# Transposes and a sum moved from VectorE to TensorE in the delta-rule solve of a streaming encoder layer

## The chip, the cores and the metric

One Trainium2 chip, one core. The metric is the device time of one execution in microseconds (us); lower is better. Engines: TensorE (PE in the profile; PEld is its weight load), VectorE (DVE), ScalarE (ACT), GpSimd (POOL), SyncE (SP, which issues the DMAs).

## The reference

One layer of a streaming encoder, on a prompt of 2048 positions and on 8 running streams of 16 positions (the sample). D_MODEL is 1024, d_ff 2816, all in float32. What matters here is group B of the mixing, a gated DeltaNet with 4 heads of 128:

```python
p = rms_norm(x, norm1) @ w_in                  # 3080 columns: u, v_A, q, k, v_B, z, beta, a
y_a = rms_norm(gelu(u) * (W_s gelu(v) + b_s))  # group A, blocks of 128 positions
q, k, v = silu(causal_conv(q, k, v)); q, k = l2norm(q), l2norm(k)
M = beta * (k k^T) * dec_strict                # strictly lower, per head
T = M + I
u, w = solve(T, [v * beta, k * beta * exp(bcum)])
delta = u - w S;  o = q_dec S + attn delta;  S = g_last S + k_dec^T delta
y_b = rms_norm(o, gdn_norm) * silu(z)
x = x + concat(y_a, y_b) @ w_o
x = x + (silu(h2 @ w_gate) * (h2 @ w_up)) @ w_down     # h2 = rms_norm(x, norm2)
```

The kernel takes chunks of 128 positions for the prompt, so the solve is one with a unit lower triangular 128x128 matrix per head and tile.

## The kernel before

It has three phases, one behind the other: the sample's mixing, the prompt's mixing (prompt_phase, the only one that the change touches) and the output phase (residual, feed-forward network, final norm).

**prompt_phase.** 16 tiles of 128 positions, four heads at a time: most operands are 128 partitions by 4x128 columns. Two streams of work are woven together on every engine, in an order that is written out by hand.

One is the filler, the input projection. It goes by items: 128 columns of w_in for four tiles at a time, 25 items for each group of four (MACRO) tiles, then 24 items of the output projection. An item is 24 matmuls of 128x512 on TensorE (L2252 to L2254: high and low parts of both operands, three products), cut into four quarters of six. ScalarE and VectorE split its weights (L1721, L1941) two items ahead, ScalarE takes the finished item out of PSUM (L1741, L1744, L1747; two banks, so item n waits for the copy of item n - 2), VectorE does the convolution taps (L1973) or, for the output projection, adds the residual (L2003, L2007).

The other is the mixing of tile t. A slot is one tile's turn: 25 quarters. `upto(t, n)` on an engine means: first do all the quarters below number n of this slot. So `upto(t, 9)` and then level_lx(0) puts level 0 behind quarter 8 on TensorE. Slots run from t = -4; the first four have filler only.

**The solve.** The inverse of T is built by doubling blocks, in six levels (LV = 6, l = 0 to 5). X and its transpose XT are both kept. VectorE builds XT = I - mt * link (L2091, L2094) and turns it into X (L2097). At level l TensorE multiplies lt and the even halves of X (level_lx, L2386, 128x64 a head), ScalarE copies the product LX out (L1850), TensorE multiplies by XT (L2400), and VectorE subtracts the result from X (L2121). The transpose XT has to follow. At the first four levels (l < SMALL = 4) X is block-diagonal with blocks of at most 32, and VectorE turns all of X block by block (L2124). At levels 4 and 5 TensorE forms a second product for XT (L2406), and VectorE subtracts it (L2129). GpSimd forms the lt of each level (L1707).

**Around the solve.** The PSUM bank gb4 (heads[4]) holds, in this order in a tile: the keys by the state (keys_state, L2414), the sums for group A's norm, the sums for the norm of o. For the last, ScalarE forms sq_o, the squares of o, from PSUM (L1869), and earlier sq_q, the squares of q scaled by eps * DK * DV (L1844); VectorE adds them (sum_squares, L2169) and TensorE sums over partitions with a matrix of ones (output_norm, L2445: one float32 product of 128x512, which the trace records as two passes). ScalarE then takes the root (L1806, L1808), switches its table, and does SiLU and GELU for the next tile (L1792, L1796, L1799, L1802) before it comes back to the filler.

Each engine works its instructions off in order. A float32 product is recorded as two passes, a transpose as one.

Of the kernel before, what the change touches and what calls it, by code (L numbers as in the profile page):

```python
# [6 lines left out]
P = 128  # L7
# [7 lines left out]
H_B = 4  # L15
DK = DV = 128
D_B = H_B * DV
CONV_W = 4
EPS = 1e-6
# [1326 lines left out]
def prompt_phase(nc, sh, region, a):  # L1346
# [6 lines left out]
    LV = LEVELS_OF[P]  # L1353
    SMALL = 4
    NI = len(ORDER)
# [26 lines left out]
    with nc.cleanup_on_exit(), ExitStack() as ctx:  # L1382
# [47 lines left out]
        sq_o = X  # L1430
        r = sb("r", [P, H_B, P])
        o_norm = ya
        wsT = sb("wsT", [P, G_A, P])
        bs = sb("bs", [P, G_A, P])
        eps_o = sb("eps_o", [P, 1])
        ws_in = kq_eb[:, 1]

        def bank(name):
# [17 lines left out]
            kk_pe qk_pe v_turned v_rows_ready sq_q_ready k_dec_ready mt_ready attn_ready  # L1456
            xt_neg xt_ready x_ready lt_ready lx_pe lx_ready xlx_pe xlxT_pe x_new xT_new lx_zeroed
            sa_pe ya_bias ya_mul sq_a_ready sq_a_hi_ready sq_a_lo_ready ssa_pe ln_a ra_ready ya_ready
            ks_pe rest_ready delta_pe delta_ready o_pe s_pe s_ready sq_o_ready sq_sum_ready sso_pe ln_o ro_ready
            o_norm_ready y_ready y_stored s_stored rows_stored mask_step  # L1460
# [220 lines left out]
        def _(pool):  # L1681
# [12 lines left out]

            step(pool.memset(halo[:], 0.0))
            step(pool.memset(eps_o[:], EPS * EPS * DK))
            for t_, pat, mul, op in ((sh["upto"], [[1, P]], -1, ALU.is_ge), (sh["after"], [[-1, P]], 1, ALU.is_gt)):
# [14 lines left out]
        def _(act):  # L1712
# [128 lines left out]
            def query_squares(t):  # L1841
                act.wait_ge(s["silu_ready"], t + 1)
                past(act, s["sso_pe"], t)
                act.activation(sq_q[:], rc[:, t % 2, 4:8], ACT.Square, scale=math.sqrt(EPS * DK * DV)).then_inc(s["sq_q_ready"], 1)  # L1844

# [29 lines left out]
            def slot(t):  # L1875
                j = (t + MACRO) // MACRO
                if t >= 0:
                    upto(t, 4)
                    key_norms(t)
                    upto(t, 5)  # L1880
                    scaled_values(t)
                    query_squares(t)
                if (t + MACRO) % MACRO == 1 and j < MACROS:
                    upto(t, 8)
                    gates_raw(j)
                    upto(t, 9)
                    gates_of(j)
# [49 lines left out]
        def _(dve):  # L1937
# [140 lines left out]
            def products(t):  # L2078
# [15 lines left out]
                dve.tensor_tensor(XT[:], XT[:], over_heads(sh["ident"][:]), ALU.add).then_inc(s["xt_ready"], 1)  # L2094
                dve.wait_ge(s["xt_ready"], t + 1)
                past(dve, s["sso_pe"], t)
                dve.transpose(flat(X[:]), flat(XT[:])).then_inc(s["x_ready"], 1)  # L2097

# [14 lines left out]
            def level(l, t):  # L2113
                if l < LV - 1:
# [6 lines left out]
                    dve.tensor_tensor(even, even, half_bank(gb[1], l), ALU.subtract).then_inc(s["x_new"], 1)  # L2121
                if l < SMALL:
                    dve.wait_ge(s["x_new"], t * (LV - 1) + l + 1)
                    dve.transpose(flat(XT[:]), flat(X[:])).then_inc(s["xT_new"], 1)  # L2124
                    return
                dve.wait_ge(s["xlxT_pe"], t * (LV - SMALL) + l - SMALL + 1)
                dve.wait_ge(s["xT_new"], levels(t, l - 1))
                odd = halves(XT[:], l, 1)
# [28 lines left out]
            def state(t):  # L2157
# [6 lines left out]
                last.then_inc(s["s_ready"], 1)  # L2164

            def sum_squares(t):
                dve.wait_ge(s["sq_o_ready"], t + 1)
                dve.wait_ge(s["sq_q_ready"], t + 1)
                dve.tensor_tensor(sq_o[:], sq_o[:], sq_q[:], ALU.add).then_inc(s["sq_sum_ready"], 1)  # L2169

# [8 lines left out]
            def slot(t):  # L2179
# [33 lines left out]
                if t >= 0:  # L2213
                    sum_squares(t)
                    state(t)
# [34 lines left out]
        def _(pe):  # L2250
# [111 lines left out]
            def keys_queries(t):  # L2362
# [3 lines left out]
                last.then_inc(s["qk_pe"], 1)  # L2366

            def gmlp(t):
                pe.wait_ge(s["va_ready"], t + 1)
                pe.wait_ge(s["attn_ready"], t + 1)  # L2370
                for c in range(G_A):
                    last = pe.matmul(heads[3][:, c], va[:, c], wsT[:, c], start=True, stop=True)
                last.then_inc(s["sa_pe"], 1)
# [16 lines left out]
            def level_xlx(l, t):  # L2390
# [5 lines left out]
                if l < LV - 1:  # L2396
# [5 lines left out]
                    last.then_inc(s["xlx_pe"], 1)  # L2402
                if l < SMALL:
                    return
                for h_ in range(H_B):
# [4 lines left out]
            def keys_state(t):  # L2410
                pe.wait_ge(s["kq_eb_ready"], t + 1)
                past(pe, s["ln_o"], t)
                for h_ in range(H_B):
# [8 lines left out]
            def solve(t):  # L2422
                pe.wait_ge(s["rest_ready"], t + 1)
                pe.wait_ge(s["xT_new"], levels(t, LV - 1))
                for h_ in range(H_B):
# [15 lines left out]

            def output_norm(t):
                pe.wait_ge(s["ln_a"], t + 1)
                pe.wait_ge(s["sq_sum_ready"], t + 1)
                pe.matmul(gb[4][:], sh["ones"][:], flat(sq_o[:]), start=True, stop=True).then_inc(s["sso_pe"], 1)  # L2445

            def slot(t):
# [9 lines left out]
                if (t + MACRO) % MACRO == 1 and j < MACROS:  # L2457
                    upto(t, 6)
                    turn_gates(j)
                upto(t, 9)  # L2460
                if (t + MACRO) % MACRO == 1 and j < MACROS:
# [683 lines left out]
```

## Time and profile before

| | |
|---|---|
| median of 3 runs | 3024.29 us (3023.98 to 3024.64) |
| the profiled execution | 3024.29 us |
| its span, first to last instruction | 3022.6 us |
| TensorE busy | 2848.0 us, 94% |
| VectorE busy | 1467.2 us, 49% |
| ScalarE busy | 980.2 us, 32% |
| prompt tiles, 325 to 1376 us | 1051 us |
| output phase, 1386 us to the end | 1636 us |
| mean granted TensorE clock | 0.969 of 2.4 GHz |

Matmuls are pipelined and their recorded ends overlap, so the busy time of TensorE is no measure of its work; the distance from the start of one to the start of a later one is. "idle before" is the time that an engine waited ahead of an instruction, with the instruction that ended the wait; "issue" stands where the profile shows none.

### The profile page before, as it was taken

What the parts mean: (1) busy time and instruction counts of PE and PEld (TensorE: products, weight loads), DVE (VectorE), ACT (ScalarE), POOL (GpSimd) and SP (SyncE); (2) the same over time, 40 slices, a digit from 0 to 9 for tenths busy, and PEclk for the clock granted to TensorE, in tenths of its full rate; (3) what the DMA queues carried; (4) which work ended last, traced back from release to release, by engine and by line L of the source; (5) the groups of instructions that cost most, each with busy time, mean ns of one, the idle gap of its engine ahead of it and who ended that gap; (6) DMA issues with size and microseconds to landing.
All of it is one profiled execution on the core that took longest, in us unless ns stands there. A gap on an engine that the chain in (4) does not pass through costs nothing.

```text
span 3022.6 us, 39819 instructions
## 1 busy us (share of the span) xinstructions
PE 2848.0 (94%) x15948; PEld 2574.9 (85%) x15948; DVE 1467.2 (49%) x2057; ACT 980.2 (32%) x1624; POOL 172.5 (6%) x155
## 2 busy tenths in 40 slices
PE   7689989989999998887999999999999999999998
PEld 6568878778878877776999999999999989999998
DVE  3355667656665754654333334543434354433444
ACT  3133445444454443543212121411111133222222
POOL 1100111111111111110000000000000000000000
PEclk9689999999999999998999999999999999999999
DMA  6245434434344357455122221522222133222220
GB/s 212 65 122 157 146 98 129 130 105 126 102 129 120 101 174 126 161 177 189 58 70 61 64 69 56 190 61 69 56 69 66 59 107 116 86 74 77 83 70 35
DMA packets 361875, 314.72 MB, mean 104 GB/s; under 512 B 15653, under 2 KB 315762, under 8 KB 359714
## 3 DMA queue, kind: packets, MB, share of 16 engines
q1 hardware_dynamic: 361762, 313.20, 34.7%
q8 instruction: 72, 1.18, 0.2%
q14 instruction: 41, 0.34, 0.0%
HBM read 254.80 MB, written 58.36 MB: 104 GB/s over the span
## 4 chain that ended last, share of the span: by engine, by line
PE 52%; DVE 1%; ACT 1%; issue 0%; DMA 0%; DVEq 0%; POOL 0%; ACTq 0%; POOLq 0%
PE gate_ps L2978 6%; PE gate_ps L2979 6%; PE gate_ps L2980 6%; PE up_ps L2979 6%; PE up_ps L2980 6%; PE up_ps L2978 6%; PE down_ps L2979 5%; PE down_ps L2978 5%; PE down_ps L2980 5%; DVE w_in_sb L2972 0%; DVE h_lo L2894 0%; ACT h_hi L2771 0%; DVE w_in_sb L2872 0%; ACT w_hi L2752 0%; DVE w_in_sb L2916 0%
## 5 line engine op out<-in xcount | busy, mean ns | idle before, releaser
L2252 PE MATMUL pr_p<-hT_hi_p,w_hi_p 128*128 128x512 f32 x992 | 427.6, 431 | 39.1 <-ACT w_in_sb L1747 21.5
L2254 PE MATMUL pr_p<-hT_hi_p,w_lo_p 128*128 128x512 f32 x992 | 396.3, 399 | 0.0
L2253 PE MATMUL pr_p<-hT_lo_p,w_hi_p 128*128 128x512 f32 x992 | 394.0, 397 | 0.0
L2978 PE MATMUL gate_ps<-h_hi,w_hi 128*128 128x384 f32 (+1 forms) x1056 | 346.1, 328 | 17.9 <-DVE h_lo L2894 15.1
L2858 DVE TENSOR_TENSOR w_in_sb<-up_ps,w_in_sb 128x384 f32<-128x384 f32 (+1 forms) x132 | 70.7, 536 | 597.5 <-PE up_ps L2980 597.5
L2980 PE MATMUL gate_ps<-h_hi,w_lo 128*128 128x384 f32 (+1 forms) x1056 | 345.9, 328 | 0.0
L2979 PE MATMUL gate_ps<-h_lo,w_hi 128*128 128x384 f32 (+1 forms) x1056 | 345.9, 328 | 0.0
L2978 PE MATMUL up_ps<-h_hi,w_hi 128*128 128x384 f32 (+1 forms) x1056 | 344.0, 326 | 0.0
L2979 PE MATMUL up_ps<-h_lo,w_hi 128*128 128x384 f32 (+1 forms) x1056 | 343.9, 326 | 0.0
L2980 PE MATMUL up_ps<-h_hi,w_lo 128*128 128x384 f32 (+1 forms) x1056 | 343.9, 326 | 0.0
L2872 DVE TENSOR_TENSOR w_in_sb<-down_ps,w_in_sb 128x1024 f32<-128x1024 f32 x187 | 228.8, 1223 | 183.1 <-PE down_ps L2980 182.2
L2978 PE MATMUL down_ps<-wd_hi,act_hi 128*128 128x512 f32 x748 | 291.6, 390 | 2.1 <-DVE w_in_sb L2872 2.1
L2979 PE MATMUL down_ps<-wd_lo,act_hi 128*128 128x512 f32 x748 | 291.6, 390 | 0.0
L2980 PE MATMUL down_ps<-wd_hi,act_lo 128*128 128x512 f32 x748 | 291.5, 390 | 0.0
L2252 PEld LDWEIGHTS pr_p<-hT_hi_p,w_hi_p 128*128 128x128 f32 x992 | 191.8, 193 | 78.8 <-issue 34.8
L2763 ACT ACTIVATE act_hi<-w_in_sb 128x384 fp32r<-128x384 f32 (+1 forms) x132 | 67.1, 508 | 532.9 <-DVE w_in_sb L2858 532.9
L1941 DVE TENSOR_TENSOR w_lo_p<-w_in_sb,w_hi_p 128x1024 fp32r<-128x1024 f32 x124 | 157.3, 1269 | 162.8 <-ACT w_hi_p L1721 162.5
L2254 PEld LDWEIGHTS pr_p<-hT_hi_p,w_lo_p 128*128 128x128 f32 x992 | 190.4, 192 | 43.9
L2253 PEld LDWEIGHTS pr_p<-hT_lo_p,w_hi_p 128*128 128x128 f32 x992 | 192.2, 194 | 33.6 <-issue 3.3
L2978 PEld LDWEIGHTS gate_ps<-h_hi,w_hi 128*128 128x128 f32 x1056 | 199.7, 189 | 19.9 <-issue 18.7
L1707 POOL TENSOR_TENSOR w_in_sb<-mt_p,link 128x512 f32<-128x512 f32 x96 | 149.8, 1567 | 1046.0 <-DVE mt_p L2087 772.6
L2979 PEld LDWEIGHTS gate_ps<-h_lo,w_hi 128*128 128x128 f32 x1056 | 199.6, 189 | 1.2
(377 smaller groups left out, 4673.3 us busy)
## 6 DMA issues: line engine op xcount, KB each, us to landing
w_in_sb<-in_w_in SPq DMA_DIRECT2D x100, 512.0 KB, 4.3
w_in_sb<-in_w_gate SPq DMA_DIRECT2D x66, 512.0 KB, 4.0
w_in_sb<-in_w_up SPq DMA_DIRECT2D x66, 512.0 KB, 5.2
w_in_sb<-in_w_down SPq DMA_DIRECT2D x33, 1024.0 KB, 4.9
stream_tiles<-w_in_sb SPq DMA_DIRECT2D x96, 256.0 KB, 2.5
w_in_sb<-stream_tiles SPq DMA_DIRECT2D x16, 1280.0 KB, 7.2
w_in_sb<-mixed_tiles SPq DMA_DIRECT2D x29, 512.0 KB, 4.5
w_in_sb<-in_w_in SPq DMA_DIRECT2D x5, 2048.0 KB, 15.9
```

The lines of the kernel that those rows point to most:

```text
L1707: pool.tensor_tensor(lt[:, l % 2], mt[:], over_heads(sh["link"][:, l + 1, :]), ALU.mult)\
L1941: dve.tensor_tensor(w_lo[:, n % RING_W], wraw[:, n % 2], w_hi[:, n % RING_W].bitcast(F32), ALU.subtract)\
L2252: pe.matmul(out, w_h, x_h, start=start, stop=False)
L2253: pe.matmul(out, w_h, x_l, start=False, stop=False)
L2254: return pe.matmul(out, w_l, x_h, start=False, stop=stop)
L2763: act_e.activation(act_hi[:, c, h * half:(h + 1) * half], act[:, h, 0:half], ACT.Copy)\
L2858: dve.tensor_tensor(act[:, h, 0:half], up_ps[h][:, 0:half], gate_act[:, h, 0:half], ALU.mult)\
L2872: dve.tensor_tensor(acc[:, t, :], down_ps[t % 2][:].rearrange("p a b -> p (a b)"), acc[:, t, :], ALU.add).then_inc(added[t], 1)
L2978: pe.matmul(out, w_h, x_h, start=start, stop=False)
L2979: pe.matmul(out, w_h, x_l, start=False, stop=False)
L2980: return pe.matmul(out, w_l, x_h, start=False, stop=stop)
```

## The change

For the prompt phase only: XT is turned into X by four transposes on TensorE (turn_x), out of PSUM by a copy on ScalarE (copy_x); the second product of a level is formed at all levels, and VectorE's transposes at levels 0 to 3 go; the squares of q and of o are no longer added on VectorE but summed by two matmuls into one bank, where a matrix filled with eps * DK * DV (eps_q) stands in for the scale.

```diff
-    SMALL = 4
...
         o_norm = ya
         wsT = sb("wsT", [P, G_A, P])
         bs = sb("bs", [P, G_A, P])
+        eps_q = sb("eps_q", [P, P])
         eps_o = sb("eps_o", [P, 1])
         ws_in = kq_eb[:, 1]
 
...
                                         channel_multiplier=per_partition))
 
             step(pool.memset(halo[:], 0.0))
+            step(pool.memset(eps_q[:], EPS * DK * DV))
             step(pool.memset(eps_o[:], EPS * EPS * DK))
             for t_, pat, mul, op in ((sh["upto"], [[1, P]], -1, ALU.is_ge), (sh["after"], [[-1, P]], 1, ALU.is_gt)):
                 step(pool.memset(t_[:], 1.0))
...
             def query_squares(t):
                 act.wait_ge(s["silu_ready"], t + 1)
                 past(act, s["sso_pe"], t)
-                act.activation(sq_q[:], rc[:, t % 2, 4:8], ACT.Square, scale=math.sqrt(EPS * DK * DV)).then_inc(s["sq_q_ready"], 1)
+                act.activation(sq_q[:], rc[:, t % 2, 4:8], ACT.Square).then_inc(s["sq_q_ready"], 1)
+
+            def copy_x(t):
+                act.wait_ge(s["x_turned"], t + 1)
+                past(act, s["sso_pe"], t)
+                act.activation(X[:], heads[4], ACT.Copy).then_inc(s["x_ready"], 1)
 
             def level(l, t):
                 act.wait_ge(s["lx_pe"], levels(t, l))
...
                     upto(t, 5)
                     scaled_values(t)
                     query_squares(t)
+                    upto(t, 8)
+                    copy_x(t)
                 if (t + MACRO) % MACRO == 1 and j < MACROS:
                     upto(t, 8)
                     gates_raw(j)
...
                                          op0=ALU.mult, op1=ALU.mult).then_inc(s["xt_neg"], 1)
                 dve.wait_ge(s["xt_neg"], t + 1)
                 dve.tensor_tensor(XT[:], XT[:], over_heads(sh["ident"][:]), ALU.add).then_inc(s["xt_ready"], 1)
-                dve.wait_ge(s["xt_ready"], t + 1)
-                past(dve, s["sso_pe"], t)
-                dve.transpose(flat(X[:]), flat(XT[:])).then_inc(s["x_ready"], 1)
 
             def attention(t):
                 dve.wait_ge(s["qk_pe"], t + 1)
...
                         dve.wait_ge(s["x_new"], t * (LV - 1) + l)
                     even = halves(X[:], l, 0)
                     dve.tensor_tensor(even, even, half_bank(gb[1], l), ALU.subtract).then_inc(s["x_new"], 1)
-                if l < SMALL:
-                    dve.wait_ge(s["x_new"], t * (LV - 1) + l + 1)
-                    dve.transpose(flat(XT[:]), flat(X[:])).then_inc(s["xT_new"], 1)
-                    return
-                dve.wait_ge(s["xlxT_pe"], t * (LV - SMALL) + l - SMALL + 1)
-                dve.wait_ge(s["xT_new"], levels(t, l - 1))
+                dve.wait_ge(s["xlxT_pe"], levels(t, l))
+                if l == 0:
+                    dve.wait_ge(s["xt_ready"], t + 1)
+                else:
+                    dve.wait_ge(s["xT_new"], levels(t, l - 1))
                 odd = halves(XT[:], l, 1)
                 dve.tensor_tensor(odd, odd, half_bank(gb[2], l), ALU.subtract).then_inc(s["xT_new"], 1)
 
...
                                                     scalar=gates[:, (t // MACRO) % 2, 1, t % MACRO, h_:h_ + 1],
                                                     in1=heads[3][:, h_], op0=ALU.mult, op1=ALU.add)
                 last.then_inc(s["s_ready"], 1)
-
-            def sum_squares(t):
-                dve.wait_ge(s["sq_o_ready"], t + 1)
-                dve.wait_ge(s["sq_q_ready"], t + 1)
-                dve.tensor_tensor(sq_o[:], sq_o[:], sq_q[:], ALU.add).then_inc(s["sq_sum_ready"], 1)
 
             def output(t):
                 dve.wait_ge(s["ro_ready"], t + 1)
...
                         gates_spread(t + 1)
                 upto(t, 24)
                 if t >= 0:
-                    sum_squares(t)
                     state(t)
                 if 0 <= t + 1 < TILES:
                     mask_decay(t + 1)
...
                     last = pe.matmul(heads[3][:, h_], rc[:, t % 2, h_], rc[:, t % 2, 4 + h_], start=True, stop=True)
                 last.then_inc(s["qk_pe"], 1)
 
+            def turn_x(t):
+                pe.wait_ge(s["xt_ready"], t + 1)
+                past(pe, s["ln_o"], t)
+                for h_ in range(H_B):
+                    last = pe.transpose(heads[4][:, h_], XT[:, h_], sh["ident"][:])
+                last.then_inc(s["x_turned"], 1)
+
             def gmlp(t):
                 pe.wait_ge(s["va_ready"], t + 1)
                 pe.wait_ge(s["attn_ready"], t + 1)
...
                         last = pe.matmul(of_head(gb[1], h_), XT[:, h_], halves(LX[l][:, h_:h_ + 1], l, 0),
                                          start=True, stop=True)
                     last.then_inc(s["xlx_pe"], 1)
-                if l < SMALL:
-                    return
                 for h_ in range(H_B):
                     last = pe.matmul(of_head(gb[2], h_), LX[l][:, h_], halves(XT[:, h_:h_ + 1], l, 1),
                                      start=True, stop=True)
...
 
             def keys_state(t):
                 pe.wait_ge(s["kq_eb_ready"], t + 1)
-                past(pe, s["ln_o"], t)
                 for h_ in range(H_B):
                     last = pe.matmul(heads[4][:, h_], k_eb[:, h_], S[:, h_], start=True, stop=True)
                 last.then_inc(s["ks_pe"], 1)
...
 
             def solve(t):
                 pe.wait_ge(s["rest_ready"], t + 1)
+                pe.wait_ge(s["x_new"], (t + 1) * (LV - 1))
                 pe.wait_ge(s["xT_new"], levels(t, LV - 1))
                 for h_ in range(H_B):
                     last = pe.matmul(heads[1][:, h_], XT[:, h_], v_rows[:, h_], start=True, stop=True)
...
                 last.then_inc(s["s_pe"], 1)
 
             def output_norm(t):
+                pe.wait_ge(s["sq_q_ready"], t + 1)
                 pe.wait_ge(s["ln_a"], t + 1)
-                pe.wait_ge(s["sq_sum_ready"], t + 1)
-                pe.matmul(gb[4][:], sh["ones"][:], flat(sq_o[:]), start=True, stop=True).then_inc(s["sso_pe"], 1)
+                pe.matmul(gb[4][:], eps_q[:], flat(sq_q[:]), start=True, stop=False)
+                pe.wait_ge(s["sq_o_ready"], t + 1)
+                pe.matmul(gb[4][:], sh["ones"][:], flat(sq_o[:]), start=False, stop=True).then_inc(s["sso_pe"], 1)
 
             def slot(t):
                 j = (t + MACRO) // MACRO
...
                 if (t + MACRO) % MACRO == 1 and j < MACROS:
                     upto(t, 6)
                     turn_gates(j)
+                if t >= 0:
+                    turn_x(t)
                 upto(t, 9)
                 if (t + MACRO) % MACRO == 1 and j < MACROS:
                     sum_gates(j)
```

## Rows read from the trace of the kernel before

**Rows 1.** The page, part 1: busy us of each engine, share, instructions.
```profile
PE 2848.0 (94%) x15948; PEld 2574.9 (85%) x15948; DVE 1467.2 (49%) x2057; ACT 980.2 (32%) x1624; POOL 172.5 (6%) x155
```

**Rows 2.** Windows; the columns: us, busy by engine (instructions), clock, DMA, GB/s.
```profile
325.00:1376.00 1051.00, 960.68 (x5539) 823.04 (x5538) 653.10 (x1138) 490.39 (x966) 149.78 (x96) 0.97 0.44 128
1386.00:3022.00 1636.00, 1620.97 (x9101) 1529.38 (x9101) 657.79 (x620) 378.86 (x479) 0.00 (x0) 1.00 0.26 81
```

**Rows 3.** Timeline of TensorE at levels 3 and 4, tile 8.
```profile
873.68 1.00 PE L2400 MATMUL gb_p<-w_in_sb,XT_p 128*128 128x64 f32 x8
...
874.80 0.39 PE L2253 MATMUL pr_p<-hT_lo_p,w_hi_p 128*128 128x512 f32 x1
...
878.23 1.00 PE L2400 MATMUL gb_p<-w_in_sb,XT_p 128*128 128x64 f32 x8
879.06 1.06 PE L2406 MATMUL gb_p<-XT_p,w_in_sb 128*128 128x64 f32 x8
...
880.25 0.39 PE L2253 MATMUL pr_p<-hT_lo_p,w_hi_p 128*128 128x512 f32 x1
```

**Rows 4.** Timeline of TensorE at the end of the same slot.
```profile
894.74 1.02 PE L2445 MATMUL gb_p<-X_p,ones 128*128 128x512 f32 x2
...
895.83 0.39 PE L2253 MATMUL pr_p<-hT_lo_p,w_hi_p 128*128 128x512 f32 x1
896.06 0.40 PE L2254 MATMUL pr_p<-hT_hi_p,w_lo_p 128*128 128x512 f32 x1
...
896.99 0.60 PE L2328 MATMUL gs_p<-ident,w_in_sb 128*128 128x128 f32 x4
...
897.66 0.39 PE L2253 MATMUL pr_p<-hT_lo_p,w_hi_p 128*128 128x512 f32 x1
```

**Rows 5.** Waits of TensorE, 320 to 1376 us: us in total, times, longest.
```profile
PE pr_p L2252 <- ACT w_in_sb L1747: 21.5, 9, 4.3
PE gs_p L2289 <- DVE w_in_sb L2022: 13.3, 6, 5.1
PE gs_p L2317 <- DVE g_p L2049: 11.4, 3, 4.2
PE pr_p L2252 <- DVE w_in_sb L2003: 10.8, 4, 5.6
PE gb_p L2386 <- issue: 5.4, 3, 1.8
...
PE gb_p L2400 <- DVE w_in_sb L2109: 4.5, 3, 2.0
...
PE gb_p L2445 <- DVE X_p L2169: 3.4, 5, 1.5
PE gb_p L2386 <- DVE X_p L2121: 3.3, 7, 1.4
```

**Rows 6.** Groups by line, VectorE: busy us, mean ns, idle before.
```profile
L2124 DVE STREAM_TRANSPOSE XT_p<-X_p 128x512 f32<-128x512 f32 x64 | 45.5, 711 | 2.2
...
L2129 DVE TENSOR_TENSOR XT_p<-XT_p,gb_p 128x256 f32<-128x256 f32 x32 | 13.5, 420 | 23.4 <-PE gb_p L2406 23.4
...
L2169 DVE TENSOR_TENSOR X_p<-X_p,sq_q_p 128x512 f32<-128x512 f32 x16 | 11.0, 688 | 21.2 <-ACT X_p L1869 21.2
```

**Rows 7.** Timeline of all engines at the start of tile 7's level 0.
```profile
784.61 0.39 PE L2252 MATMUL pr_p<-hT_hi_p,w_hi_p 128*128 128x512 f32 x1
...
785.45 1.66 DVE L2094 TENSOR_TENSOR XT_p<-XT_p,ident 128x512 f32<-128x512 f32 x1
...
787.95 0.52 PE L2386 MATMUL gb_p<-X_p,w_in_sb 128*128 128x64 f32 x3 [1.82 <-issue]
```

**Rows 8.** Timeline of all engines at the start of tile 9's slot.
```profile
905.22 0.60 ACT L1747 ACTIVATE w_in_sb<-pr_p 128x512 f32<-128x512 f32 x1
...
905.96 0.76 PE L2252 MATMUL pr_p<-hT_hi_p,w_hi_p 128*128 128x512 f32 x1 [4.27 <-ACT w_in_sb L1747]
...
906.53 0.63 PE L2253 MATMUL pr_p<-hT_lo_p,w_hi_p 128*128 128x512 f32 x1
```

More of the change, by code:

```diff
@@ L1456, in prompt_phase @@
             kk_pe qk_pe v_turned v_rows_ready sq_q_ready k_dec_ready mt_ready attn_ready
-            xt_neg xt_ready x_ready lt_ready lx_pe lx_ready xlx_pe xlxT_pe x_new xT_new lx_zeroed
+            xt_neg xt_ready x_turned x_ready lt_ready lx_pe lx_ready xlx_pe xlxT_pe x_new xT_new lx_zeroed
             sa_pe ya_bias ya_mul sq_a_ready sq_a_hi_ready sq_a_lo_ready ssa_pe ln_a ra_ready ya_ready
-            ks_pe rest_ready delta_pe delta_ready o_pe s_pe s_ready sq_o_ready sq_sum_ready sso_pe ln_o ro_ready
+            ks_pe rest_ready delta_pe delta_ready o_pe s_pe s_ready sq_o_ready sso_pe ln_o ro_ready
             o_norm_ready y_ready y_stored s_stored rows_stored mask_step
```

## The prediction

> **What bounds the kernel now.** I read the page of the profile first. TensorE is recorded busy for 94% of the span, VectorE for 49%, ScalarE for 32% [rows 1]. That makes TensorE the suspect, but the change touches one phase only, the prompt phase from about 175 to 1376 us, and there only the sixteen tiles whose work begins at 325 us. So I asked for the busy times of that stretch: of 1051 us TensorE is busy 960.7, VectorE 653.1, ScalarE 490.4, and the granted clock is 0.97 [rows 2]. TensorE idles 90.3 us there, 5.6 us a tile, while VectorE has 398 us to spare. The output phase behind it (1636 us at clock 1.00) isn't touched and I take it as constant.
>
> Next the timeline of TensorE inside one slot, because busy times of pipelined matmuls overlap and can't be added: a price has to be read from start to start. Between the small matmul groups stand groups of six 128x512 matmuls of the input projection (a quarter item), which follow each other at 0.23 us [rows 4]. The order is written out by hand, so nothing fills a gap, and nothing moves out of the way of an added group: where TensorE doesn't wait, an added matmul is added time.
>
> Last the waits of TensorE in that stretch: 85.4 us in thirteen rows, the eight that matter in [rows 5]. Their place decides how much of the added work is hidden.
>
> **The change, part by part.** It takes work from VectorE and gives it to TensorE and ScalarE.
>
> *The second level product (xlxT) at levels 0 to 3.* Four 128x64 products a level, recorded as eight passes. At level 4 the kernel before already issues it behind the first product. From L2400 to the second matmul of the filler takes 880.25 - 878.23 = 2.02 us with it, 874.80 - 873.68 = 1.12 us at level 3 without it: 0.90 us for the group [rows 3]. Four levels: 3.60 us a tile. Nothing on TensorE hides it, since it stands in order ahead of the filler.
>
> What a smaller number would need: a pass over 512 columns costs 0.43 us (next item), so eight passes of 64 columns would be 0.43 us if columns set the price; the row shows 0.90, twice that, so I take the row. TensorE: Matmul & The Clock Gate of the Trainium skill (Back-to-back issue gap) gives an isolated matmul of 64 columns a gap of about 29 ns, by which eight would cost 0.23 us and the four levels 0.9 us a tile; it adds that in pairs of weight load and matmul both set the spacing, and the row bears that out.
>
> *The sum of squares as two matmuls.* Before, one f32 product of 128x512: from its start to the second filler matmul 895.83 - 894.74 = 1.09 us, less the 0.23 us between two fillers: 0.86 us [rows 4]. The change issues another such product ahead of it: +0.86 us a tile. The memset of its constant runs at the start of the phase on GpSimd, beside the transfer that everything waits for there: nothing.
>
> *Turning X on TensorE.* Four transposes of 128x128: L2328 to the second filler matmul is 897.66 - 896.99 = 0.67 us, less 0.23: 0.44 us [rows 4]. It stands one filler quarter (six matmuls, 1.37 us) ahead of level 0. ScalarE then copies 128x512 out of PSUM; its like, the squares at L1869, has no row here, but the kept item, L1747, the same shape from PSUM, takes 0.60 us [rows 8]. The copy, about 0.6 us and its signals, fits under the quarter, with some 0.6 us over. So I take 0.44 us and nothing for the copy; without that cover it would be up to 1 us a tile, 16 us in all. Behind the copy in ScalarE's queue stand the norm of a tile ahead and the gate exponentials, both with more than 2 us before anybody needs them.
>
> On transposes VectorE: DVE Perf Modes of the Trainium skill (The three transpose paths; Rules for kernel authors) speaks against the change: for blocks of 32 it calls VectorE's the fastest, with 311 ns against 390 ns for one of 128x128 on TensorE. At 390 ns each four would cost 1.56 us instead of 0.44 us, and the sum would be 18 us higher. In the rows four take 711 ns on VectorE and 0.44 us of TensorE, so the rule does not hold for the time of the operation; it is the engine that has the work that matters.
>
> *What VectorE loses and gains.* Five transposes of 0.711 us (four are the row, the first, of X, is as long), one sum of 0.688 us; instead four subtractions of 0.42 us [rows 6]: 3.56 + 0.69 - 1.68 = 2.56 us less a tile, 41 us in all. It isn't the bound, so this is worth only what it takes out of TensorE's waits.
>
> Work added on TensorE: 3.60 + 0.86 + 0.44 = 4.90 us a tile, 78.4 us for sixteen.
>
> **What the waits give back.** Wait by wait [rows 5]:
> The wait for the item that ScalarE keeps (L1747, 21.5 us) stands at a slot's end. TensorE's sum of squares, ScalarE's root, two table switches, SiLU and GELU, then the copy: a chain from 894.74 to 905.82 us [rows 4, 8]. The added product stands ahead of that chain and lengthens it by what it lengthens TensorE's queue. It gives nothing back; neither do the two waits of L2003 at a slot's end (7.3 of its 10.8 us, the longest 5.6).
> The gates (L2317, 11.4 us, three tiles): the turn falls into the wait (0.44), and VectorE's chain ends one transpose earlier (0.71): 1.15 us each, 3.5 us.
> Tiles 3, 7 and 11 begin with VectorE behind. In tile 7 (776 to 842 us) XT is ready at 785.45 + 1.66 = 787.11, while the change would have TensorE turn it at 784.61 [rows 7]. So the wait of 1.8 us for X (a row of "issue", 5.4 us in three tiles) becomes one of 2.5 us for XT, then 0.44 + 1.37 us until level 0 at 789.0 instead of 787.95. This is given back at once: the next wait (L2109, 4.5 us) and the one for the first update of X (L2121, 2.4 us of its 3.3 in these tiles) end when VectorE does, 0.71 us earlier than now. Of 0.44 + 0.90 us added there, none shows, and 0.71 us is gained: 2.05 us a tile, 6.2 us.
> The wait for the sum of squares (L2169, 3.4 us) goes with the sum, and the other 0.9 us of L2121 go since the second product gives the update 0.9 us more: 4.3 us.
> For the rows of the last four tiles (L2289, 13.3 us, and 3.4 us of L2003) VectorE is nearer by 0.7 us, and those among the levels have added matmuls to wait behind; against that one of 5 us comes after everything. I take 7 of these 16.7 us.
> Together 3.5 + 6.2 + 4.3 + 7 = 21 us.
> The clock falls to its lower level behind the longer waits: after 4.27 us of idle one filler takes 0.63 us where it took 0.39 [rows 3, 8]. Some waits get shorter, one gets longer; I take nothing, and 5 us either way for the range.
>
> **Sum.** The profiled execution took 3024.29 us (span 3022.6, the rest lies around it), which is also the median of the three runs. 3024.3 + 78.4 - 21 = 3081.7, so 3082 us, 1.9% slower. Less than 0.2%, some 6 us, can't be told from no change here.
>
> **Rivals.**
> 1. More is given back. Not only 21 but all waits away from the slots' ends, about 45 us, hide added work: 3024.3 + 78.4 - 45 = 3058, with the clock 3053. For it: VectorE is 2.56 us lighter a tile. Against: more than half of those waits stand ahead of level 1, where only 1.34 of the 4.90 us are added. Chance 0.13 (3045 to 3062).
> 2. A new wait. TensorE turns X a quarter earlier than X was wanted, and two hand-overs (TensorE to ScalarE to TensorE) take the place of VectorE's own. If the copy stands behind a split of weights, which is longer than itself, level 0 waits up to 1 us a tile: 3082 + 16 = 3098, and with a give-back near 10 us 3109. For it: in tiles 3, 7, 11 the turn certainly waits. Against: in the others XT is ready before the turn's place. Chance 0.13 (3103 to 3120).
> 3. The added products cost by their columns: 1.7 instead of 3.6 us a tile, 3051. The level 4 row is against it. Chance 0.02.
> 4. The other side: VectorE paces the slot. TensorE's mean idle of 5.6 us a tile would take the added 4.90, and the slot would shrink by VectorE's 2.56 us: 3024 - 41 = 2983. This decides only if VectorE releases a wait in every slot and the idle lies where the work is added. At the levels TensorE hardly waits: L2386 and L2400 together 13.2 us in sixteen tiles [rows 5]. Chance 0.03.
> 5. It cancels: nearly all 85 us of waits absorb added work (-7 us), time unchanged. Chance 0.01.
>
> **Numbers.** The forecast, chance 0.68, spans 3062 to 3103: give-back between 40 and 10 us, clock included. The range of 8 in 10 takes in the near edge of rivals 1 and 2: 3058 to 3108. Slower 0.96, same 0.01, faster 0.03.
>
> **What would show it.** In the changed profile: a level 0 to 3 group of both products takes 0.9 us more from start to filler; the two f32 products of the norm 1.7 us in place of 0.86; a turn of 0.44 us; slots longer by 3 to 5 us, all from 325 us on, the output phase's length unchanged. In tiles 3, 7, 11 the wait stands at the turn, about 2.5 us. The boundary wait of 4.3 us stays. I am wrong if the second product costs under 0.6 us, if level 0 waits for the copy in most tiles, or if the slots grow by under 2 us.

## The result and the profile after

| | before | changed |
|---|---|---|
| median | 3024.14 us (4 runs, 3023.16 to 3024.64) | 3078.55 us (4 runs, 3072.72 to 3080.86) |
| profiled execution | 3024.29 us | 3080.38 us |

The ratio is 1.0177, 95% interval 1.0161 to 1.0193: 54 us slower. The forecast was 3082 us. One execution of the kernel e1 below was slow (3292.93 us at a granted clock of 0.833) and is left out of its median.

The page of the changed kernel, its span and part 1 (the row of before is [rows 1]):

```profile
span 3078.7 us, 41068 instructions
...
PE 2916.8 (95%) x16556; PEld 2639.5 (86%) x16556; DVE 1425.7 (46%) x2025; ACT 987.5 (32%) x1640; POOL 167.4 (5%) x156
```

TensorE has 608 recorded passes more, VectorE 42 us less. The window of the output phase, columns as in [rows 2]:

```profile
1440.00:3078.00 1638.00, 1620.88 (x9101) 1529.30 (x9101) 659.46 (x622) 380.90 (x480) 0.00 (x0) 0.99 0.26 81
```

I measure the stretch of the tiles by two instructions that both kernels have: from the first turn of the keys of tile 0 to the first matmul of the output phase. That is 325.52 to 1386.11 us before and 321.68 to 1442.25 us after: 1060.6 and 1120.6 us, 60.0 us more. The rest of the execution, whose code is the same but for one memset at its start, took 1963.7 and 1959.8 us; the 3.9 us between them lie ahead of tile 0 (325.52 and 321.68 us), and the output phase took 1636.5 us in both. In the thirteen profiled executions of this study the rest lies between 1956.1 and 1963.7 us. So I name the stretch beside each median. Each stretch is read from one execution, and the one of before has the longest rest of the thirteen: for each of the twelve other kernels, the stretch comes out 1.2 to 6.4 us longer against it than the median does. Its 1060.6 us are thus probably 3 or 4 us shorter than is usual for this kernel (an estimate from these differences), and differences like the 60.0 that much too large.

The same stretch as windows, before and after; the third figure from the right is the granted clock, 0.96 in both:

```profile
325.52:1386.11 1060.59, 960.16 (x5538) 822.74 (x5536) 659.07 (x1142) 497.54 (x971) 150.31 (x99) 0.96 0.44 128
321.68:1442.25 1120.57, 1033.54 (x6145) 890.97 (x6144) 617.84 (x1110) 504.98 (x987) 145.14 (x99) 0.96 0.42 122
```

**The three prices.** TensorE's timeline at level 3 of tile 8, which before had the first product alone [rows 3]:

```profile
902.60 1.00 PE L2405 MATMUL gb_p<-w_in_sb,XT_p 128*128 128x64 f32 x8
903.43 1.06 PE L2409 MATMUL gb_p<-XT_p,w_in_sb 128*128 128x64 f32 x8
904.30 0.48 PE L2250 MATMUL pr_p<-hT_hi_p,w_hi_p 128*128 128x512 f32 x1
904.61 0.39 PE L2251 MATMUL pr_p<-hT_lo_p,w_hi_p 128*128 128x512 f32 x1
```

From L2405, the first product, to the second filler matmul L2251: 904.61 - 902.60 = 2.01 us, before 1.12. The two products of the norm in the same slot, before 1.09 us for the one [rows 4]:

```profile
924.55 1.02 PE L2448 MATMUL gb_p<-sq_q_p,eps_q_p 128*128 128x512 f32 x2
925.41 1.02 PE L2450 MATMUL gb_p<-X_p,ones 128*128 128x512 f32 x2
...
926.50 0.39 PE L2251 MATMUL pr_p<-hT_lo_p,w_hi_p 128*128 128x512 f32 x1
```

926.50 - 924.55 = 1.95 us. And the turn of X in tile 8, all engines, with ScalarE's copy (L1850) behind it and level 0 (L2391) at the end:

```profile
879.91 0.60 PE L2370 MATMUL gb_p<-ident,XT_p 128*128 128x128 f32 x4
...
880.54 0.60 ACT L1850 ACTIVATE X_p<-gb_p 128x512 f32<-128x512 f32 x1 [2.62 <-PE gb_p L2370]
880.58 0.40 PE L2251 MATMUL pr_p<-hT_lo_p,w_hi_p 128*128 128x512 f32 x1
...
881.74 0.44 PE L2391 MATMUL gb_p<-X_p,w_in_sb 128*128 128x64 f32 x3
```

From turn to second filler matmul 0.67 us, as in [rows 4]. The copy ends at 881.14 us, level 0 starts at 881.74: the quarter covers it with 0.6 us over.

Tile 10 has no recorded wait and a granted clock of 1.00 in both kernels. Its whole slot, before and after:

```profile
974.57:1031.66 57.09, 57.09 (x339) 49.38 (x338) 40.29 (x70) 27.73 (x54) 9.41 (x6) 1.00 0.43 129
1010.49:1072.35 61.86, 61.86 (x378) 53.88 (x377) 35.87 (x68) 28.27 (x55) 8.91 (x6) 1.00 0.40 119
```

It grew by 4.77 us, for the 4.90 us that the prices add up to.

**The waits.** TensorE's waits in the tiles, columns as in [rows 5]:

```profile
PE pr_p L2250 <- ACT w_in_sb L1748: 21.5, 9, 4.3
PE gs_p L2287 <- DVE w_in_sb L2030: 10.6, 6, 5.1
PE pr_p L2250 <- DVE w_in_sb L2011: 10.2, 4, 5.6
PE gs_p L2315 <- DVE g_p L2057: 8.5, 3, 3.3
PE gb_p L2370 <- DVE XT_p L2102: 7.1, 3, 2.4
...
PE gb_p L2391 <- DVE X_p L2126: 2.4, 2, 1.2
```

All rows together make 72.1 us, before 85.4. ScalarE's row is what it was (21.5), L2003 is now L2011 (10.8 to 10.2), the gates went from 11.4 to 8.5, the squares (L2169, 3.4) and the keys (L2109, 4.5) are gone, the first updates of X are down from 3.3 to 2.4, and the 5.4 us that stood as "issue" ahead of level 0 stand ahead of the turn as 7.1.

Tile 7 shows the exchange. Its slot starts at 776.42 us before and at 800.38 us after. All engines at its start in the changed kernel, then level 1, VectorE's update of X and TensorE behind it, in the changed kernel and before (columns as in [rows 7]):

```profile
809.40 1.63 DVE L2102 TENSOR_TENSOR XT_p<-XT_p,ident 128x512 f32<-128x512 f32 x1
...
811.09 0.66 PE L2370 MATMUL gb_p<-ident,XT_p 128*128 128x128 f32 x4 [2.35 <-DVE XT_p L2102]
...
812.97 1.00 PE L2391 MATMUL gb_p<-X_p,w_in_sb 128*128 128x64 f32 x8
```

```profile
821.23 0.41 DVE L2126 TENSOR_TENSOR X_p<-X_p,gb_p 128x256 f32<-128x256 f32 x1
821.78 1.07 PE L2391 MATMUL gb_p<-X_p,w_in_sb 128*128 128x64 f32 x8 [1.19 <-DVE X_p L2126]
```

```profile
798.33 0.42 DVE L2121 TENSOR_TENSOR X_p<-X_p,gb_p 128x256 f32<-128x256 f32 x1
798.89 1.08 PE L2386 MATMUL gb_p<-X_p,w_in_sb 128*128 128x64 f32 x8 [0.48 <-DVE X_p L2121]
```

XT is ready at 809.40 + 1.63 = 811.03, the turn has waited 2.35 us for it, and level 0 starts at 812.97, 12.6 us into the slot where before it was 11.5. But level 1 starts at 821.78, 21.4 us into the slot; before it was 22.5. So all that was added ahead of it is gone, and 1.07 us more. VectorE sets this: level 1 waits for its update of X in both kernels, and between the end of XT and the start of that update VectorE works without a recorded pause, for 821.23 - 811.03 = 10.20 us, before for 798.33 - 787.11 = 11.22. Of the 1.02 us less, 0.71 is the transpose that VectorE no longer does; the same other steps took 0.3 us less, for which no run shows the reason.

The clock differs here too. Windows between level 0 and level 1, before and after:

```profile
793.40:798.80 5.40, 5.00 (x22) 4.19 (x22) 5.26 (x11) 0.00 (x0) 0.00 (x0) 0.68 0.71 183
```

```profile
814.00:821.00 7.00, 6.58 (x44) 5.43 (x43) 6.90 (x15) 1.82 (x3) 1.56 (x1) 1.00 0.40 106
```

Before, two waits of 1.8 and 2.0 us lay close together, and the clock was at its lower level for a part of the stretch (0.68 as a mean); after, with one wait of 2.35 us, it stayed at the upper one. But TensorE then waits for VectorE either way, only longer when it comes sooner (1.19 us for 0.48), so this piece of lower clock doesn't account for the earlier start of level 1.

### The profile page after: what moved, and what is told of

It reads as the page before. It is cut to its first block, busy times and chain, and to the rows that moved or that the text cites. A ratio compares the mean times of both kernels' runs of the same rounds, so it can differ in the third digit from the quotient of the medians.

```text
span 3078.7 us, 41068 instructions
## 1 busy us (share of the span) xinstructions
PE 2916.8 (95%) x16556; PEld 2639.5 (86%) x16556; DVE 1425.7 (46%) x2025; ACT 987.5 (32%) x1640; POOL 167.4 (5%) x156
## 4 chain that ended last, share of the span: by engine, by line
PE 51%; DVE 1%; ACT 1%; issue 0%; DMA 0%; DVEq 0%; POOL 0%; ACTq 0%; POOLq 0%
PE gate_ps L2985 6%; PE gate_ps L2987 6%; PE gate_ps L2986 6%; PE up_ps L2986 6%; PE up_ps L2987 6%; PE up_ps L2985 6%; PE down_ps L2986 5%; PE down_ps L2985 5%; PE down_ps L2987 5%; DVE w_in_sb L2979 0%; DVE h_lo L2901 0%; ACT h_hi L2778 0%; DVE w_in_sb L2879 0%; ACT w_hi L2759 0%; DVE w_in_sb L2923 0%
## 5 line engine op out<-in xcount | busy, mean ns | idle before, releaser
L2250 PE MATMUL pr_p<-hT_hi_p,w_hi_p 128*128 128x512 f32 x992 | 428.2, 432 | 38.5 <-ACT w_in_sb L1748 21.5
L2251 PE MATMUL pr_p<-hT_lo_p,w_hi_p 128*128 128x512 f32 x992 | 394.8, 398 | 0.0
L2251 PEld LDWEIGHTS pr_p<-hT_lo_p,w_hi_p 128*128 128x128 f32 x992 | 192.0, 194 | 33.3 <-issue 3.3
```

What stands on the lines that cost most here:

```text
L2250: pe.matmul(out, w_h, x_h, start=start, stop=False)
L2251: pe.matmul(out, w_h, x_l, start=False, stop=False)
```

## Experiments

All ratios are against the kernel before on the same chip. Lines of the experiments' kernels shift by a few against those of before; the names in the rows tell them.

**The change in its three parts.** Each of the first three kernels has one part alone (the lines that tell them; the rest of each part is as in the change).

```diff
 e1: second product at all levels, no transposes of VectorE at levels 0 to 3
-                if l < SMALL:
-                    return
                 for h_ in range(H_B):
                     last = pe.matmul(of_head(gb[2], h_), LX[l][:, h_], halves(XT[:, h_:h_ + 1], l, 1),
 ...
 e2: X from TensorE and ScalarE
-                dve.transpose(flat(X[:]), flat(XT[:])).then_inc(s["x_ready"], 1)
+                act.activation(X[:], heads[4], ACT.Copy).then_inc(s["x_ready"], 1)
 ...
 e3: the squares summed by two products
-                dve.tensor_tensor(sq_o[:], sq_o[:], sq_q[:], ALU.add).then_inc(s["sq_sum_ready"], 1)
+                pe.matmul(gb[4][:], eps_q[:], flat(sq_q[:]), start=True, stop=False)
 ...
```

e1. 

> The kernel before with one part of the change alone: the second product for XT at all six levels, VectorE's transposes at levels 0 to 3 gone; X still comes from VectorE's transpose, the squares are still summed there. Theory (TensorE is the bound; an added group costs its 0.90 us wherever TensorE does not wait): 16 x 4 x 0.90 = 57.6 us, less some 6 us that waits take back (tiles 3, 7, 11, where VectorE is late at the first update of X, and the last tiles): 3076 us, 3070 to 3080. Rival (VectorE paces the levels, its relief of 0.29 us a level is worth something): 3060 or less. Rival (columns set the price): 3051.

e2. 

> The kernel before with the second part alone: X from four transposes on TensorE and a copy on ScalarE. Theory: 16 x 0.44 = 7.0 us, and waits take back 1.15 us in each of tiles 1, 5, 9 (gates) and about 1.1 us in each of tiles 3, 7, 11 and of the last three: about 3024 us, -3 to +3. Rival (the two hand-overs make level 0 wait): 3030 to 3040.

e3. 

> The kernel before with the third part alone: the sum of squares as two products on TensorE, VectorE's addition gone. Theory: 16 x 0.86 = 13.8 us, less the 3.4 us of waits for VectorE's sum: +10 us, 3034 us. Rival (the norm stands ahead of ScalarE's chain at the slot's end, and what VectorE is freed of shortens it): 3024 to 3028.

| | median us | ratio, 95% interval | stretch us |
|---|---|---|---|
| before | 3024.66 | | 1060.6 |
| e1, second product | 3071.81 | 1.0149 (1.0128 to 1.0169) | 1114.1 (+53.5) |
| e2, turn | 3020.03 | 0.9989 (0.9979 to 0.9998) | 1058.0 (-2.6) |
| e3, norm | 3035.78 | 1.0037 (1.0022 to 1.0051) | 1072.9 (+12.3) |
| all three (the change) | 3078.55 | 1.0177 (1.0161 to 1.0193) | 1120.6 (+60.0) |

The parts add up: +47.2, -4.6 and +11.1 us make 53.7, the change has 54 (in the stretches, one execution each, 63.2 and 60.0). The second product is the change's cost. The turn is not a cost: it adds 7 us of work to TensorE, and the time falls by 0.1%. That fall is at the edge of what can be told (the interval ends at 0.9998); that it cost less than its 7 us is clear. TensorE's waits in e2 show where it went:

```profile
PE gs_p L2321 <- DVE g_p L2056: 9.8, 3, 3.3
...
PE gb_p L2376 <- DVE XT_p L2101: 7.0, 3, 2.4
PE gb_p L2397 <- DVE X_p L2125: 5.3, 6, 2.1
```

The gates' wait is down by 1.6 us, L2109 (4.5) is gone, the wait ahead of level 0 has become the turn's (5.4 to 7.0), and 2.0 us come back at the update of X (3.3 to 5.3). All rows together make 79.4 us, 6.0 less than before, beside 7.0 us of work. In e1 the gates (11.1) and the keys (4.5) are waited for much as before; the wait for the update of X falls from 3.3 to 1.4 us, the one of L2289 from 13.3 to 12.0:

```profile
PE gb_p L2384 <- DVE X_p L2120: 1.4, 2, 0.9
```

**Is VectorE's relief worth anything?** e4 gives TensorE the work of the second product and leaves VectorE all of its own.

```diff
                 if l < SMALL:
+                    for h_ in range(H_B):
+                        pe.matmul(of_head(gb[2], h_), sh["ident"][:], halves(wsT[:, h_:h_ + 1], l, 1),
+                                  start=True, stop=True)
                     return
```

> The kernel before with four more 128x64 float32 products at each of levels 0 to 3 of a tile, from constants into a bank that nobody reads there: TensorE has the second product's work, VectorE keeps its transposes and waits for nothing new. Theory: the time of e1 within 3 us, since VectorE's relief is worth little: 3073 to 3081. Rival (VectorE's relief in e1 is worth its 0.29 us a level or more): above e1 by 10 us or more.

3075.16 us, ratio 1.0158 (1.0141 to 1.0175), stretch 1114.2: e1 and e4 are 3.4 us apart, with intervals that overlap, and in the stretch 0.1 us. So e1's time is the time of the added products; 18 us less work on VectorE (64 transposes of 0.711 us for 64 subtractions of 0.42) are worth nothing that can be told. With that rival 4 (VectorE paces the slot) falls, and with the 0.89 us measured for a group rival 3 (columns set the price).

**Does the place of the added product matter?** e3 has it ahead of what releases ScalarE's chain. e5 keeps the kernel before and puts an idle one of the same shape behind. Its added wait for s_ready stands in no row of TensorE's waits.

```diff
                 pe.matmul(gb[4][:], sh["ones"][:], flat(sq_o[:]), start=True, stop=True).then_inc(s["sso_pe"], 1)
+                pe.wait_ge(s["s_ready"], t + 1)
+                pe.matmul(gb[3][:], sh["ones"][:], flat(bs[:]), start=True, stop=True)
```

> The kernel before with one idle float32 product of 128x512 a tile, from constants into a free bank, issued directly behind the product of the norm instead of ahead of it. Theory (at a slot's end TensorE runs out of filler while ScalarE's chain, released by the norm's product, is still on its way; work ahead of the product lengthens the chain, work behind it falls into the wait): 16 x 0.86 = 13.8 us, of which the waits for L1747 (nine times) and some for L2003 take back 8 to 10: 3029 us, clearly under the 3036 of the norm alone. Rival (the place makes no difference): 3034 to 3038.

3024.88 us, ratio 1.000 (0.9991 to 1.001), stretch 1066.4 (+5.8). The same 13.8 us of work cost 12.3 us of stretch ahead of the chain and 5.8 behind it, in the medians 11 and 0 (I had expected 3029 us for e5). The rows, first ScalarE's of e3, then three of e5:

```profile
PE pr_p L2248 <- ACT w_in_sb L1749: 21.5, 9, 4.3
```

```profile
PE pr_p L2252 <- ACT w_in_sb L1747: 15.6, 6, 3.4
...
PE pr_p L2252 <- DVE w_in_sb L2003: 9.3, 4, 4.8
...
PE pr_p L2252 <- DVE hT_lo_p L1947: 3.3, 2, 3.0
```

ScalarE's wait stays at 21.5 us in e3 and falls by 5.9 us in e5, and two rows of waits for VectorE (L2003, L1947) fall by 1.5 us each. That is 8.9 us, of which some come back at waits for VectorE in the tiles: the gates' rises from 11.4 to 12.6 us, the keys' from 4.5 to 6.1, the update of X from 3.3 to 5.9. All rows together make 79.2 us in e5, 6.2 less than before for 13.8 us of work. In e3 they make 81.6, and of the 3.8 us less 3.4 are the wait for VectorE's sum, which e3 doesn't have. The clock may have a share in the difference as well, which was not measured by itself: it was 0.965 to 0.968 in the executions of e3 and 0.969 to 0.971 in those of e5.

**Are these waits really the order's?** v1 moves one step of ScalarE: where a slot's end had the waits of 4.3 and 2.0 us, the finished item is kept before GELU and its table loads. In the code these are the slots whose next tile is the first or the second of its group of four, not a first or a last.

```diff
                     if t + 1 < DONE:
-                        upto(t + 1, 1)
+                        upto(t + 1, {0: 3, 1: 2}.get((t + 1) % MACRO, 1))
```

> The kernel before with one step moved on ScalarE: at a slot's end the finished item is kept before GELU and its two table loads, not behind them, where the next tile is a first or a last of its group of four. Theory (the waits of 4.3 and 2.0 us for L1747 are ScalarE's chain): three waits of 4.3 and three of 2.0 shrink by 3 to 4 and 2 us, and the stretches at the lower clock behind them go: 3024 - 15 to 20 = 3006 us. Rival (what GELU releases is needed as early, so the wait comes back at the keys' norm or at level 0): 3020 to 3024.

3012.76 us, ratio 0.9956 (0.994 to 0.9973), stretch 1053.0. Faster, but by 12 us and not by 15 to 20:

```profile
PE gs_p L2317 <- DVE g_p L2049: 14.6, 3, 5.0
...
PE gb_p L2386 <- DVE X_p L2121: 9.1, 8, 2.3
...
PE pr_p L2252 <- ACT w_in_sb L1747: 3.7, 6, 0.8
```

The wait for L1747 is down by 17.8 us (3.2 us of it come back as L1741, another item), but the gates' is up by 3.2 and that for the update of X by 5.8 us. A part came back at the next hand-over, as the rival said, but not the whole.

v4 moves VectorE's attention mask and decayed keys forward, in every tile; in tiles 3, 7 and 11 TensorE waits for the keys.

```diff
                     products(t)
-                    upto(t, 7)
                     attention(t)
                     decayed_keys(t)
```

> The kernel before with VectorE's attention mask and decayed keys moved from behind quarter 6 to directly behind the making of X. Theory: in tiles 3, 7 and 11 the first product with XT no longer waits for the decayed keys (4.5 us in all), and with it goes part of the slow clock; the filler's splits have time to spare: 3024 - 3 to 6 = 3020 us. Rival (VectorE's filler work only comes later and the item's split or the first update of X is waited for instead): 3024 or more.

3034.75 us, ratio 1.0032 (1.0019 to 1.0044), stretch 1073.2: slower by 10 us, against my theory (3020 us). The 4.5 us for the keys are gone, but:

```profile
PE pr_p L2251 <- DVE w_in_sb L2003: 13.9, 4, 5.6
PE gb_p L2385 <- DVE X_p L2121: 12.0, 6, 4.1
```

The first update of X is waited for 12.0 us instead of 3.3, and the added rows 13.9 instead of 10.8. In tiles like tile 7 VectorE has no time over between XT and the first update (see above); a step put forward puts the next one back. All rows together make 93.3 us, 7.9 more than before, and the granted clock was lower (0.965 over the profiled execution, before 0.969); what the clock cost by itself was not measured.

v2 moves the gates of the next group forward, in tiles 1, 5 and 9 alone.

```diff
                     products(t)
+                    if t % MACRO == 1 and j < MACROS:
+                        gates_raw(j)
                     upto(t, 7)
 ...
-                if (t + MACRO) % MACRO == 1 and j < MACROS:
+                if t < 0 and (t + MACRO) % MACRO == 1 and j < MACROS:
```

> The kernel before with one order changed on VectorE: in tiles 1, 5 and 9 the gates of the next group stand directly behind the making of X, ahead of quarters 5 and 6 and of the attention mask. Theory: TensorE's three waits of 3.3 to 4.2 us for the gates fall to about 1 us, and the slow clock behind them goes: -8 to -14 us, 3013 us. Rival (what is moved back makes the first update of X late there): 3020 or more.

3009.57 us, ratio 0.9954 (0.9939 to 0.997), stretch 1050.0:

```profile
PE gb_p L2388 <- DVE X_p L2121: 5.7, 8, 1.8
...
PE gs_p L2319 <- DVE g_p L2049: 1.6, 3, 0.8
```

11.4 us of waits became 1.6, the updates of X took 2.4 us of it back, and the stretch is 10.6 us shorter.

**A faster version.** v5 has the turn, v1, v2 and v4 together, v6 leaves v4 out. a6 is the whole change with v1 and v2.

> The turn of X on TensorE (the one part of the change that gained), with ScalarE keeping its item before GELU, and on VectorE the gates of the next group and the decayed keys directly behind the making of XT. Theory: -4.6 for the turn, -15 to -20 for ScalarE's order, -8 to -10 for the gates (three waits of 3.3 to 4.2 us shrink to about 1), -3 for the keys: 2990 to 2995 us, faster than both kernels. Rival (each released wait comes back at the next hand-over): 3010 or more.

> v5 without the early decayed keys, which alone cost 10 us: the turn of X on TensorE, ScalarE's item kept before GELU, VectorE's gates early. If the parts add up as they did so far, v5 less that 10 us: 2987 us, 2984 to 2992. Rival (in v5 the early keys cost nothing, since the other moves had already freed VectorE there): 2995 to 3000.

> The whole change with the same two moves (ScalarE's item kept before GELU, VectorE's gates early). With most of ScalarE's waits gone, those that are left are VectorE's, so its relief by the change could be worth more here. Theory (TensorE is the bound there too): 60 us above v6, as e1 and e3 cost 48 and 11 us: 3046 us, 3040 to 3052. Rival (VectorE has become the bound beside TensorE, and the second product hides in its waits): within 45 us of v6.

| | median us | ratio, 95% interval | stretch us |
|---|---|---|---|
| v5 | 2997.04 | 0.9909 (0.9893 to 0.9926) | 1036.7 (-23.9) |
| v6 | 2995.53 | 0.9909 (0.9896 to 0.9923) | 1036.2 (-24.4) |
| a6 | 3051.99 | 1.0093 (1.0077 to 1.0108) | 1090.2 (+29.6) |

v6 is 28 us faster than the kernel before and 83 us faster than the change. The waits are not all of it: their rows sum to 66.3 us, 19.1 less than before, and the turn adds 7.0 us of work, which leaves 12 us of the 24.4. The granted clock rose with the shorter waits, to 0.974 to 0.976 in the executions of v6 from 0.967 to 0.970 in those of before, and in the stretch the lower level lasted 52.9 us in place of 83.0. What the turn has of the 28 us isn't shown, as v1 and v2 were not run together without it. v5 and v6 are the same: beside the other moves the early keys cost nothing, though alone they cost 10 us, and why they don't was not looked into further. I had expected 2990 to 2995 for v5, which it missed by 2 us, and 2987 for v6 by adding up, which was wrong; the rival that the early keys cost nothing in v5 came true. Rows of v6, then one of a6:

```profile
PE gb_p L2378 <- DVE XT_p L2101: 12.6, 9, 2.4
...
PE gb_p L2399 <- DVE X_p L2125: 9.9, 10, 1.8
...
PE pr_p L2258 <- ACT w_in_sb L1747: 3.7, 6, 0.8
...
PE gs_p L2323 <- DVE g_p L2056: 2.1, 3, 0.7
```

```profile
PE gb_p L2393 <- DVE X_p L2126: 4.8, 6, 1.2
```

a6 is 56 us above v6, where e1 and e3 cost 58 us above the kernel before: VectorE's relief is hardly worth more there. With most of ScalarE's and the gates' waits gone, those for VectorE are the largest left (12.6 and 9.9 us in v6); the change takes 5.1 us out of the second and the 3.4 us for the sum of squares. All rows of a6 make 58.7 us, 7.6 less than in v6.

## Why the prediction was right, and the term that was off

*TensorE is the bound, and the order is fixed.* Right: e4 costs what e1 costs, within what can be told.

*The prices.* The forecast 0.90 us for a second product, 0.86 for a sum and 0.44 for a turn were measured as 0.89, 0.86 and 0.44, and tile 10, where nothing waits, grew by 4.77 us for the 4.90 forecast. The copy of X fits under its quarter with the 0.6 us that I gave it. The rule of the Trainium skill (VectorE: DVE Perf Modes, Rules for kernel authors), that VectorE's transpose is the fastest for blocks of 32, would have spoken against this part. Here four transposes took TensorE 0.44 us in place of VectorE's 0.71, with a copy of 0.60 us on ScalarE, and the part cost nothing (e2, ratio 0.9989).

*What the waits give back.* I said 21 us. With the work at the forecast 78.4 us it was 78.4 - 60.0 = 18.4 us by the stretch and 78.4 - 54.4 = 24.0 by the medians, so the total is right as far as these can tell. Its make-up is what was mis-sized. Of the waits themselves only 13.3 us went (85.4 to 72.1). The last four tiles gave L2289 2.7 us and L2003 0.6, 3.3 for my 7; why they gave less was not looked into. The gates gave 2.9 for the 3.5 forecast. In tile 7 level 1 starts 1.07 us earlier in the slot for my 0.71. The slots of tiles 3, 7 and 11 grew by 1.8, 1.8 and 2.6 us, where I had 4.90 - 2.05 and less 0.48 for the sum of squares, 2.4 us. In two of them that is under the 2 us that I had named as a sign of being wrong; the mean of the sixteen is 3.75 us.

The other 18.4 - 13.3 = 5.1 us stand in no row of waits. I had set such a term, the clock's, at nothing on balance, and over the whole stretch it was near that: the mean is 0.96 in both, and the lower level lasted 83.0 us before and 82.4 after. A part is that a row of waits counts less than the wait costs. In tile 6 before, TensorE at level 1:

```profile
733.78 0.40 PE L2254 MATMUL pr_p<-hT_hi_p,w_lo_p 128*128 128x512 f32 x1
734.46 1.08 PE L2386 MATMUL gb_p<-X_p,w_in_sb 128*128 128x64 f32 x8 [0.28 <-DVE X_p L2121]
```

From start to start it is 0.68 us, without a wait 0.23: a wait recorded as 0.28 us costs 0.45, and the second product hides all of it. How much of the 5.1 us this makes in all was not measured.

*The boundary wait gives nothing back.* Right: 21.5 us in both, and e5 shows that it would have, had the product stood behind.

*The sum.* 3082 forecast, 3078.55 measured. The profiled execution took 3080.38 = 3024.29 + 60.0 - 3.9, where the 3.9 us lie ahead of tile 0, in code that didn't change; so a miss of 1 to 3 us is no measure of the terms.

*The rivals.* No new wait came from the copy (rival 2); the turn's wait is the 2.35 us foreseen, in the three tiles foreseen. More was not given back (rival 1).

## What to carry to other kernels

Price an added matmul group from start to start beside its likes in the trace, then ask of each wait of the bound engine what ends it and whether the new work stands ahead of or behind that: the same product cost 12 us of stretch ahead of another engine's chain and 6 behind it. Taking work from an engine that isn't the bound gained nothing by its amount (18 us, no difference), but a single step taken off the way to a hand-over gave back at least its own cost (the turn of X). A wait that is moved away partly comes back at the next hand-over, so look at the sum of all waits after a move, and try moves together as well as alone. Look at the granted clock of each kernel as well: in the faster version it was higher.

## What the runs showed of the hardware that I had not expected

The same wait was followed by a different clock. In the changed kernel the turn of X waits 2.35 us in tile 7 and 2.36 us in tile 11 (no other wait in the 20 us before either). The windows from the turn on:

```profile
811.09:816.00 4.91, 4.91 (x32) 4.35 (x32) 4.91 (x8) 3.95 (x8) 2.64 (x2) 1.00 0.03 13
1083.05:1087.96 4.91, 4.91 (x23) 4.33 (x24) 4.91 (x8) 1.01 (x3) 1.38 (x2) 0.65 0.02 9
```

So the length of one wait does not tell what the clock does behind it; why the two differ no run here shows. And the stretch ahead of tile 0, alike in all kernels but for one memset in some, ended between 318.08 and 325.52 us in the thirteen profiled executions, while the output phase took 1635.3 to 1637.1 us.
